# Expert weights of a hybrid diffusion layer: gate and up loaded as float32 and cast by VectorE, down cast ahead

### Which function is being tuned?

```python
BATCH, SEQ, D_MODEL = 8, 4096, 1024
N_EXPERTS, CAPACITY_FACTOR, D_EXPERT = 16, 2, 2048
...
def expert_choice_ffn(h, w_router, w_gate, w_up, w_down):
    Bn, N, D = h.shape
    cap = max(1, CAPACITY_FACTOR * N // N_EXPERTS)          # 512 tokens per expert
    logits = jnp.einsum('bnd,de->bne', h, w_router, preferred_element_type=jnp.float32)
    aff = jax.nn.softmax(logits, axis=-1)
    top_w, top_idx = lax.top_k(jnp.swapaxes(aff, 1, 2), cap)
    xe = jax.vmap(lambda hb, ib: hb[ib])(h, top_idx)
    g = jnp.einsum('becd,edf->becf', xe, w_gate)
    u = jnp.einsum('becd,edf->becf', xe, w_up)
    y = jnp.einsum('becf,efd->becd', jax.nn.silu(g) * u, w_down)
    y = y * top_w[..., None].astype(y.dtype)
    return jax.vmap(lambda ib, yb: jnp.zeros((N, D), yb.dtype).at[ib.reshape(-1)].add(yb.reshape(-1, D)))(top_idx, y)
...
        # one layer; proj = h @ w_in, then two mixers
        y_a = chunk_gmlp(jax.nn.gelu(u_a), jax.nn.gelu(v_a), ...)
        y_b = window_gqa(qh, kh, vh, k_ctx, v_ctx, attn_sink[l])
        merged = g_a * (y_a @ w_proj_a[l]) + g_b * (y_b @ w_proj_b[l])
        x = x + g1 * (merged @ w_out[l])
        h2 = modulate(rmsnorm(x, norm2_g[l]), sh2, sc2)
        x = x + g2 * expert_choice_ffn(h2, w_router[l], w_exp_gate[l], w_exp_up[l], w_exp_down[l])
    return rmsnorm(x, final_g)
```

### Which lines change?

Only the down weights are still cast ahead, by 32 transfers of 2 MB (bf16) over stages 1 and 2. Gate and up weights are loaded in stage 4 as float32, 16 pieces of 1 MB for each expert, into five staging buffers, and cast into bfloat16 buffers: the pieces of expert 0 by ScalarE during stage 3, all others by VectorE, 16 casts of 128x2048 in 24 steps of an expert. There is one set of gate/up buffers and one down buffer (two before). The PSUM banks go round over six, and two are kept for the transposes of the next expert's tokens, which now stand among the first four down products and are read by ScalarE alone. The scaling of the output is one VectorE instruction, where ScalarE and VectorE each had one.

```diff
--- before.py
+++ after.py
@@ -82,8 +82,6 @@
     acc_d = nc.dram_tensor("acc_s", [L, D], F32, kind="Internal").ap()
     h2_d = nc.dram_tensor("h2_s", [L, D], BF16, kind="Internal").ap()
     aff_d = nc.dram_tensor("aff_s", [L, NE], F32, kind="Internal").ap()
-    wg_s = nc.dram_tensor("wg_s", [NE, 4, 128, 8, 512], BF16, kind="Internal").ap()
-    wu_s = nc.dram_tensor("wu_s", [NE, 4, 128, 8, 512], BF16, kind="Internal").ap()
     wd_s = nc.dram_tensor("wd_s", [NE, 128, 16, D], BF16, kind="Internal").ap()
     g1_s = nc.dram_tensor("g1_s", [128, D], F32, kind="Internal").ap()
 
@@ -135,16 +133,10 @@
     cast_n = [0]
 
     def pool_cast_to(upto):
-        while cast_n[0] < min(upto, 160):
-            ex, j = divmod(cast_n[0], 10)
-            if j < 8:
-                u = j // 2
-                src, dst = (wgv, wg_s) if j % 2 == 0 else (wuv, wu_s)
-                i = pool.dma_start(out=dst[ex, u], in_=src[ex, :, :, u * 512:(u + 1) * 512])
-            else:
-                c = slice((j - 8) * 8, (j - 7) * 8)
-                i = pool.dma_start(out=wd_s[ex][:, c, :], in_=wdv[ex, :, c, :])
-            i.then_inc(s_cast, 16)
+        while cast_n[0] < min(upto, 2 * NE):
+            ex, j = divmod(cast_n[0], 2)
+            c = slice(j * 8, (j + 1) * 8)
+            pool.dma_start(out=wd_s[ex][:, c, :], in_=wdv[ex, :, c, :]).then_inc(s_cast, 16)
             cast_n[0] += 1
 
     with ExitStack() as top:
...
+        mid = ExitStack()
+        A2_bc = sb(mid, "A2_bc", [128, D])
+        B2_bc = sb(mid, "B2_bc", [128, D])
         p1w = ExitStack()
         w1 = sb(p1w, "w1", [128, 8, 3072], BF16)
         wpa = sb(p1w, "wpa", [128, 8, D], BF16)
@@ -566,7 +559,7 @@
                 join([pool], end0)
                 pool.wait_ge(s_bias, 8)
                 for i in range(NT + 2):
-                    pool_cast_to(int(160 * (i + 1) / 66.0))
+                    pool_cast_to(int(2 * NE * (i + 1) / 66.0))
                     t = i - 1
                     if 0 <= t < NT:
                         for h in range(2):
@@ -1306,7 +1299,7 @@
                 pool.dma_start(out=mask[:], in_=mask_d).then_inc(s_w2, 16)
                 pool.wait_ge(s_c2, 80)
                 for i in range(NT + 4):
-                    pool_cast_to(int(160 * (34 + i) / 66.0))
+                    pool_cast_to(int(2 * NE * (34 + i) / 66.0))
                     if 0 <= i - 3 < NT:
                         pool_mg(i - 3, 0)
                         pool_mg(i - 3, 1)
@@ -1316,7 +1309,7 @@
                         pool_rope(i, 2)
                     if 0 <= i - 3 < NT:
                         pool_h2b(i - 3)
-                pool_cast_to(160)
+                pool_cast_to(2 * NE)
 
             stage2_sp()
             stage2_pe()
@@ -1328,6 +1321,59 @@
 
 
 
+
+        mid.close()
+        e4 = ExitStack()
+        NS = 5
+        wgu = [[sb(e4, "w%s%d" % ("gu"[m], h), [128, 8, 1024], BF16) for h in range(2)] for m in range(2)]
+        wd = sb(e4, "wd", [128, 16, D], BF16)
+        stg = [sb(e4, "stg%d" % i, [128, 2, 1024]) for i in range(NS)]
+        s_stg = [sem("stg%d_loaded" % i) for i in range(NS)]
+        s_cst_a, s_cst_d = sem("piece_cast_act"), sem("piece_cast_dve")
+        s_wd = sem("wd_loaded")
+        s_gu, s_dn = sem("gate_up_pe"), sem("down_pe")
+
+        def piece(P):
+
+            ex, r = divmod(P, 16)
+            h, kq, m = r // 8, (r % 8) // 2, r % 2
+            return ex, h, kq, m
+
+        def cast_at(P):
+
+            return (s_cst_a, P + 1) if P < 16 else (s_cst_d, P - 15)
+
+        def sp_piece(P):
+            ex, h, kq, m = piece(P)
+            if P >= NS:
+                sp.wait_ge(*cast_at(P - NS))
+            src = (wgv, wuv)[m][ex, :, 2 * kq:2 * kq + 2, h * 1024:(h + 1) * 1024]
+            sp.dma_start(out=stg[P % NS][:], in_=src).then_inc(s_stg[P % NS], 16)
+
+        def sp_wd(ex, hh):
+            if hh == 0 and ex >= 1:
+                sp.wait_ge(s_dn, 8 * ex)
+                sp.wait_ge(s_wd, 32 * ex)
+            c = slice(hh * 8, (hh + 1) * 8)
+            sp.dma_start(out=wd[:, c, :], in_=wd_s[ex][:, c, :]).then_inc(s_wd, 16)
+
+        def stage4_sp():
+            join([sp], end2)
+            sp.wait_ge(s_cast, 16 * 2 * NE)
+            for P in range(16 * NE):
+                sp_piece(P)
+                if P >= 16 and P % 16 in (1, 2):
+                    sp_wd(P // 16 - 1, P % 16 - 1)
+            sp_wd(NE - 1, 0)
+            sp_wd(NE - 1, 1)
+
+        def act_first_casts():
+            join([act], end2)
+            for P in range(16):
+                ex, h, kq, m = piece(P)
+                act.wait_ge(s_stg[P % NS], 16 * (P // NS + 1))
+                act.activation(out=wgu[m][h][:, 2 * kq:2 * kq + 2, :], in_=stg[P % NS][:],
+                               func=AF.Copy).then_inc(s_cst_a, 1)
 
         s_c3 = sem("stage3_consts")
         s_tpe, s_tact, s_tdve = sem("affT_pe"), sem("affT_act"), sem("affT_dve")
@@ -1548,23 +1594,21 @@
                     i.then_inc(s_oread_a, 1)
 
             stage3_act_loads()
+            stage4_sp()
+            act_first_casts()
             stage3_dve()
             stage3_pe()
             stage3_act()
             end3 = [(s_idx, 1), (s_acc, 16 * NT), (s_h2, 16 * NT), (s_aff, 16 * NT)]
 
 
-        s_wgu = [sem("wgu%d_loaded" % i) for i in range(4)]
-        s_wd = [sem("wd%d_loaded" % i) for i in range(2)]
         s_xe = [sem("xe%d_gathered" % i) for i in range(2)]
         s_ag = [sem("affg%d_gathered" % i) for i in range(3)]
-        s_xt_pe, s_xt_act, s_xt_dve = sem("xeT_pe"), sem("xeT_act"), sem("xeT_dve")
-        s_gu, s_silu2, s_prod = sem("gate_up_pe"), sem("silu_done"), sem("prod_done")
-        s_dn, s_ysc, s_yg2 = sem("down_pe"), sem("y_scaled"), sem("y_gated")
+        s_xt_pe, s_xt_act = sem("xeT_pe"), sem("xeT_act")
+        s_silu2, s_prod = sem("silu_done"), sem("prod_done")
+        s_ysc = sem("y_scaled")
         s_ysb = [sem("ysb%d_scattered" % i) for i in range(4)]
         with ExitStack() as ph:
...
             xe = [[sb(ph, "xe%d_%d" % (i, c), [128, D], BF16) for c in range(4)] for i in range(2)]
             affg = [[sb(ph, "affg%d_%d" % (i, c), [128, NE]) for c in range(4)] for i in range(3)]
...
-            def sp_unit(gu):
-                ex, u = gu // 4, gu % 4
-                if gu >= 4:
-                    sp.wait_ge(s_gu, 8 * (gu - 3))
-                sp.dma_start(out=wgu[gu % 4][:, 0, :, :], in_=wg_s[ex, u]).then_inc(s_wgu[gu % 4], 16)
-                sp.dma_start(out=wgu[gu % 4][:, 1, :, :], in_=wu_s[ex, u]).then_inc(s_wgu[gu % 4], 16)
-
-            def sp_wd(ex):
-                if ex >= 2:
-                    sp.wait_ge(s_dn, 8 * (ex - 1))
-                for hh in range(2):
-                    c = slice(hh * 8, (hh + 1) * 8)
-                    sp.dma_start(out=wd[ex % 2][:, c, :], in_=wd_s[ex][:, c, :]).then_inc(s_wd[ex % 2], 16)
-
-            def stage4_sp():
-                join([sp], end3)
-                sp.wait_ge(s_cast, 16 * 160)
-                sp_unit(0)
-                sp_unit(1)
-                sp_wd(0)
-                sp_unit(2)
-                for ex in range(NE):
-                    for u in range(4):
-                        if 4 * ex + u + 3 < 4 * NE:
-                            sp_unit(4 * ex + u + 3)
-                        if u == 3 and ex + 1 < NE:
-                            sp_wd(ex + 1)
 
...
-                    pool.wait_ge(s_yg2, 8 * ex + 2 * c + 2)
+                    pool.wait_ge(s_ysc, 8 * ex + 2 * c + 2)
                     ix = bass.IndirectOffsetOnAxis(ap=idx_i[:, ex, c:c + 1], axis=0)
                     pool.indirect_dma_start(out=acc_d, out_offset=ix, in_=ysb[c][:], in_offset=None,
                                             compute_op=ALU.add).then_inc(s_ysb[c], 16)
@@ -1634,98 +1651,129 @@
                         pool_gather(ex + 2)
                 pool_scatter(NE - 1)
 
+
+            def bank(ex, i):
+
+                return (40 * ex + i) % 6
+
+            def pe_bank(ex, i):
+                if 40 * ex + i >= 6:
+                    e, v = divmod(40 * ex + i - 6, 40)
+                    if v >= 32:
+                        pe.wait_ge(s_ysc, 8 * e + v - 31)
+                    elif v % 2:
+                        pe.wait_ge(s_prod, 16 * e + v // 2 + 1)
+                    else:
+                        pe.wait_ge(s_silu2, 16 * e + v // 2 + 1)
+                return ps[bank(ex, i)]
+
             def pe_xeT(ex, k):
 
-                if ex >= 1:
-                    pe.wait_ge(s_ysc, 8 * (ex - 1) + k + 1)
                 if k == 0:
                     pe.wait_ge(s_xe[ex % 2], 64 * (ex // 2 + 1))
+                if 8 * ex + k >= 2:
+                    pe.wait_ge(s_xt_act, 8 * ex + k - 1)
                 for c in range(4):
-                    i = pe.transpose(bank_b(k)[:, c * 128:(c + 1) * 128], xe[ex % 2][c][:, k * 128:(k + 1) * 128], ident_b[:])
```

(134 more changed lines are left out.)

### What does the profiler show before the change?

One profiled execution on the slowest core, in us unless ns is written; L12 is line 12 of the kernel. 1 busy time (PEld: TensorE's weight loads), 2 busy tenths in 40 slices (PEclk: granted clock), 3 DMA queues, 4 the chain that ended last, 5 costly groups with the idle time before them and its releaser, 6 DMA issues.

```text
span 4691.4 us, 57072 instructions; the slowest of 8 cores (4650.1 to 4691.4 us)
## 1 busy us (share of the span) xinstructions
PE 3295.5 (70%) x17785; PEld 1624.6 (35%) x17785; DVE 1630.3 (35%) x4805; ACT 1391.3 (30%) x2843; POOL 706.8 (15%) x758
## 2 busy tenths in 40 slices
PE   4675464845137767667766777629999999999990
PEld 4232232322013333333333333324444444444440
DVE  0253242532124444454455455351212212222225
ACT  0142242422024444444444444301112112112113
POOL 1011021111111111111111121002112112111000
PEclk9887777877558788888888888759999999999995
DMA  8699999999967475347445454317565565565528
GB/s 187 187 133 127 128 136 126 143 127 121 165 107 110 100 116 103 88 96 136 98 91 129 94 104 91 90 41 238 184 195 166 185 190 171 188 182 171 186 61 296
DMA packets 276965, 655.06 MB, mean 140 GB/s; under 512 B 19872, under 2 KB 152768, under 8 KB 256064
## 3 DMA queue, kind: packets, MB, share of 16 engines
q0 software_dynamic: 189984, 268.46, 42.9%
q1 hardware_dynamic: 85776, 382.67, 23.2%
q10 hardware_dynamic: 912, 0.28, 0.0%
HBM read 775.87 MB, written 294.39 MB: 228 GB/s over the span
## 4 chain that ended last, share of the span: by engine, by line
PE 55%; issue 14%; DVE 14%; DMA 9%; ACT 4%; POOL 2%; another core or an unknown queue 1%; DVEq 1%; SPq 0%; ACTq 0%; POOLq 0%
PE ps L126 49%; DMA s_xt<-x 3%; PE ps L788 2%; DMA s_wblk<-w_ada 2%; ACT s_hT L348 2%; DVE s_qrot L1131 1%; DVE s_rt L1126 1%; DMA s_xin<-acc_s 1%; DMA s_xt<-w_out 1%; DVE s_h2f L1193 1%; PE ps L803 1%; DVE s_rt L1132 1%; DVE s_h2f L1196 1%; DVE s_qrot L1135 1%
## 5 line engine op out<-in xcount | busy, mean ns | idle before, releaser
L126 PE MATMUL ps<-s_w,s_hT 128*128 128x512 bf16 x2832 | 776.8, 429 | 266.9 <-ACT s_hT L348 146.5
L126 PE MATMUL ps<-s_xeT,s_wgu 128*128 128x512 bf16 x4096 | 888.5, 380 | 20.5 <-DVE s_xeT L1711 19.1
L126 PEld LDWEIGHTS ps<-s_xeT,s_wgu 128*128 128x128 bf16 x4096 | 400.0, 98 | 503.9 <-issue 25.4
L126 PEld LDWEIGHTS ps<-s_w,s_hT 128*128 128x128 bf16 x2832 | 294.4, 108 | 662.4 <-issue 433.9
L126 PE MATMUL ps<-s_wd,s_hTm 128*128 128x512 bf16 x2048 | 444.6, 379 | 18.3 <-DVE s_hTm L1715 18.3
L1004 ACT ACTIVATE s_PT<-ps 128x512 bf16<-128x512 f32 x632 | 348.9, 599 | 280.0 <-PE ps L788 280.0
L1715 DVE TENSOR_TENSOR s_hTm<-ps,s_sg 128x512 bf16<-128x512 f32 x256 | 176.5, 692 | 729.1 <-PE ps L126 690.4
L1701 ACT ACTIVATE s_sg<-ps 128x512 f32<-128x512 f32 x256 | 152.2, 597 | 721.1 <-PE ps L126 709.1
L126 PEld LDWEIGHTS ps<-s_wd,s_hTm 128*128 128x128 bf16 x2048 | 199.2, 98 | 263.7 <-issue 25.7
L1623 POOL DMA_INDIRECT acc_s<-s_ysb,s_idx_i x64 | 100.9, 1576 | 1163.7 <-DVE s_ysb L1720 1083.5
L788 PE MATMUL ps<-s_QT,s_KTc 64*128 64x512 bf16 x256 | 107.7, 446 | 174.0 <-DVE s_yb L1164 174.0
(11 more groups left out here) (214 smaller groups left out, 4294.5 us busy)
## 6 DMA issues: line engine op xcount, KB each, us to landing
wg_s<-w_exp_gate POOLq DMA_DIRECT2D x64, 1024.0 KB, 24.1
wu_s<-w_exp_up POOLq DMA_DIRECT2D x64, 1024.0 KB, 24.6
wd_s<-w_exp_down POOLq DMA_DIRECT2D x32, 2048.0 KB, 37.9
s_wgu<-wg_s SPq DMA_DIRECT2D x64, 1024.0 KB, 7.1
s_wgu<-wu_s SPq DMA_DIRECT2D x64, 1024.0 KB, 9.3
s_wd<-wd_s SPq DMA_DIRECT2D x32, 2048.0 KB, 14.5
s_xt<-x SPq DMA_DIRECT2D x64, 512.0 KB, 9.4
s_wblk<-w_ada SPq DMA_DIRECT2D x12, 2048.0 KB, 10.4
```

Of the source, the lines that this page charges most:

```text
L126: inst = pe.matmul(out, l, r, start=(i == 0), stop=(i == n - 1))
```

### What were the times without the change?

| | before |
|---|---|
| median of 3 runs | 4716.8 us (4711.98 to 5015.78) |
| profiled execution: span of the slowest core | 4691.4 us |
| stage 0 | 0 to about 197 us |
| stage 1 | about 197 to 1194 us |
| stage 2 | about 1194 to 3048 us, first matmul at 1331 us |
| stage 3 | about 3048 to 3152 us |
| stage 4 | about 3152 to 4560 us, PE busy from 3171 us |
| stage 5 | about 4560 to 4691 us |
| queue q0 (software, GpSimd): MB, share of 16 engines | 268.46 MB, 42.9% |
| queue q1 (hardware): MB, share of 16 engines | 382.67 MB, 23.2% |
| VectorE product s_hTm (L1715), 128x512 | 692 ns |
| VectorE s_vh (L508), 128x1024 float32 to bf16 in SBUF | 812 ns |

### What happened to the run time?

The kernel now needs 5.4% less time.

The changed kernel takes 0.9459 of the time of the kernel before (95% interval 0.9431 to 0.9486). The medians over all executions are 4554.23 us against 4800.39 us, but some executions of both kernels were disturbed; the ratio and the medians given further down leave those out, and the others of the changed kernel took 4454.5 and 4462.0 us. The forecast was a gain of 342 us; the ratio makes it 255 us of 4717.

A forecast was written before the change was run, and what follows sets the result against it. The prediction took stage 1 as bound by casts outrunning the DMA and stage 4 by TensorE, with DMA the tight part. It summed 4717 - 255 - 55 - 20 - 22 + 10 = 4375 us, range 4290 to 4525.

The forecast's parts named there:

- GpSimd stuck in issuing casts: Stage 1: GpSimd's five waits in issuing casts, 349 us in all, go; stage 1 ends about 255 us earlier.
- The weights of stage 2 behind the backlog: Start of stage 2: without queued casts the first matmul comes 80 us after stage 1 instead of 137, gaining 55.
- The rest of stage 2: Stage 2 after its first matmul: some 20 us gained from the remaining waits for casts.
- Casts on VectorE: Stage 4: VectorE gets 16 casts of about 1.5 us on top of 18 us per expert, far from full.
- Transposes out of the path: Stage 4: transposes and their copies leave the path between experts, about 1.5 us each, 20 to 25 us in all.
- The DMA "just fits": Stage 4: 8.4 MB more per expert at 2.84 us per MB, share about 0.88 near 280 GB/s; 10 us lost.
- a rival: Stage 4: float32 loads miss 280 GB/s, an expert takes 115 us, 448 us lost, 4835 us; chance of slower 0.04.
- Its milder form: Stage 4: 96 us per expert instead of 87, giving 4530 us and setting the upper bound; no separate chance given.

### Why was the prediction right ahead of the experts and wrong in them?

**The main cause of the outcome.** The kernel became 5.4% faster because 128 of the 160 casts from DRAM to DRAM are gone from GpSimd's queue; that won 340 us before the experts begin. With these casts put back into the changed kernel it took 4764 us, 79 us more than the kernel before in the same job, with the same five long waits of GpSimd (345 us). The change then gave 109 us back in the expert stage, because its float32 loads are slow, and they are slow because of which addresses they read.

**GpSimd stuck in issuing casts: right.** The forecast took 255 us off stage 1, as 349 us of waits less the tile of work that the other engines still did in each of five waits. Stage 1 ended 261 us earlier (1194.7 to 933.7). The long waits of TensorE there had been 190.8 us for ScalarE and 55.0 for VectorE, 49 us for each of the five where the forecast had 52, and none of them is left. They make 246 us; where the other 15 of the 261 came from is not traced. The DMA engines had been full at 132 GB/s, with 90% of their time in the casts' queue; after the change that queue takes 32.5% (300 to 900 us, before and then after; packets, MB, share of 16 engines):

```profile
q0 software_dynamic: 47469, 58.30, 90.1%
...
q0 software_dynamic: 13521, 27.26, 32.5%
```

**The weights of stage 2 behind the backlog: right.** The forecast was that the first matmul of stage 2 would come 80 us after stage 1 instead of 137, a gain of 55. It came after 78 us, a gain of 58.

**The rest of stage 2: half right.** 20 us were forecast, 34 measured. Not foreseen was a loss of 13 us in the search stage, 123.2 to 136.7 us. The float32 pieces of expert 0 are now issued there, and the chain shows the search's own constants landing in 19.8 us, where it showed 1.8 before; that the one slows the other is likely, but no run tested it alone.

**Casts on VectorE: right.** 1.5 us each was the estimate; the casts of 128x2048 took 1.22 to 1.25 us, and VectorE was busy 36% of the expert stage.

**Transposes out of the path: right in kind, a little small.** 20 to 25 us were forecast. In the variants whose weights come in time, the stage takes 1385 us instead of 1402 (means of 8 cores), so 17 us less. TensorE had waited 19 us for VectorE's copies of the transposes; with the halves alternating it waits 1.3 us for them, on ScalarE. No run put the transposes back alone, so a part may belong to the other edits of the stage.

**The DMA "just fits": the step that failed.** Ahead of the experts 330 us were forecast and 340 measured, so the miss is all in the expert stage. The forecast charged the 8.4 MB more per expert at 2.84 us of all engines per MB, the mean of the hardware queue over the whole kernel, and came to a share of 0.88 near 280 GB/s, with 10 us lost. In the expert stage that queue in fact paid 2.61 us per MB before the change and pays 3.63 after it (3.50 to 3.67 over the eight cores), as these lines show for 1100 us of that stage, before and then after:

```profile
q1 hardware_dynamic: 18226, 159.93, 37.9%
...
q1 hardware_dynamic: 53370, 239.69, 79.1%
```

The engines were full, at a share of 0.96, with only 253 GB/s. With five pieces in flight and the engines full, the pieces in the chain of waits took 28 to 34 us to land, and VectorE waited 277 us for them. Behind it TensorE waited 109 us (78.1 for products that VectorE owed it, 30.6 for casts; some 18 of this it had before), and after a long stall it ran its first products slower: 16 took 6.28 us instead of 3.45. The mean granted clock of the stage was 0.96 instead of 1.00, and TensorE was busy for 1398 us of it, where it had been for 1363 before. So the stage did not become 12 us shorter, as the forecast's terms add up to (22 won, 10 lost), but 109 us longer.

The forecast also named a rival: float32 loads from all cores do not reach 280 GB/s, late pieces block VectorE and through it TensorE. Its milder form, 96 us per expert, was close to what the slowest core did (94.5). The chain from late pieces to TensorE happened as it said. The reason it gave, the sum of the bytes from all cores, is not the one: the same bytes from other addresses came at 280 to 283 GB/s on all eight cores.

**What made a MB cost 3.6 us.** A piece takes the left 4 KB of 256 rows of 8 KB, and eight pieces in a row do so before the next eight take the right 4 KB. With the second line of each partition taken from the other half of its row, and nothing else changed, the kernel took 4337 us, where the changed kernel took 4422 us in the same job, and an expert 86.6 us instead of 91.3 (means of 8 cores). The DMA engines then moved 280 to 283 GB/s at a share of 0.91 to 0.95, near what the forecast had asked of them (280 at 0.88). Three more variants agree: 4 KB lines from a dense megabyte, 8 KB lines from a dense megabyte, and 8 KB lines with gaps of 8 KB all take 86.5 or 86.6 us per expert (8 cores each). 4 KB packets copied from SBUF instead of DRAM take 86.7 us per expert at 2.56 us per MB, so packets of this size are no burden for the engines. What is shown is that reading one parity of 4 KB blocks for a long stretch is slow when all eight cores do it. Why it is slow, no run shows. How much of it comes from two or more cores reading in this way at once is open as well; no run had a core alone.

The Trainium skill (DMA: Bandwidth & Descriptors, Latency and other measured facts) tells of a similar loss for copies between HBM tensors whose rows lie a large power of two apart, from 214 GB/s to 103, undone by 4 KB of padding, and calls the aliasing of memory channels an unverified inference. The runs here agree that a shift of 4 KB can matter, with 259 against 283 GB/s, though here the pitch is only 8 KB and the second figure is what the kernel asks for and not a limit.

The Trainium skill (HBM Reference, Specifications (TRN2)) gives about 358 GB/s for each of two cores that stream together. The changed kernel's full engines, at 250 to 269 GB/s by core and run, stayed well under that; no run here tests the figure itself.

### What carries over to other kernels?

Price a planned transfer by rows of the same kind in the same stage, and by its pattern of addresses, not by the whole kernel's mean per MB; then check the share of the DMA engines against the GB/s, since full engines at a rate that other stages exceed mean that each packet is slow. When a wide row-major matrix is loaded in column halves, let the transfers in flight mix the halves, or take whole rows. Casts queued on an engine that also computes can stop that engine and the whole pipeline when the DMA falls behind; a consumer stage that loads the uncast data itself is worth pricing against those waits.

### What did the runs show of the hardware that was not expected?

- With all eight cores reading, 4 KB lines that all lie at the same parity of 4 KB cost 3.5 to 3.7 us of all 16 engines per MB; lines of the same size at both parities cost 2.9 to 3.2, and 4 KB lines from SBUF 2.6 to 2.7.
- The loss differs between cores: in its first run the changed kernel took 90.7 to 92.2 us per expert on cores 0 to 3 and 92.7 to 95.0 on cores 4 to 7, in its second 91.5 to 92.0 and 90.3 to 91.3, while every variant that mixed parities held all its cores within 86.3 to 87.0 us.
- GpSimd can be held for 61 to 88 us in the issue of one cast while the DMA engines are full (five times in each of two kernels), and TensorE then goes without work for about 49 us of it.
